# GpSimd centres most pieces of the third block's two layer norms, and VectorE finishes the last two pieces of the last one

## The diff under test

GpSimd gets a third task in each layer norm, after its sums: it subtracts the mean from pieces 1, 2 and 3 of `ln1`, and from pieces 1, 2, 4 and 5 of `ln2`. A new semaphore (`_pool_centre`) tells VectorE when a piece is centred. VectorE still centres piece 0 of both norms and piece 3 of `ln2`. The pieces of `ln2` are cut anew: 2, 4, 4, 2, 2 and 2 channel tiles in place of 4, 4, 4, 2 and 2. VectorE applies gain and bias to the last two of them (`dve_affine`, two `tensor_scalar` instructions for each piece), and SP waits for VectorE before it sends these two.

```diff
@@ -2766,15 +2766,18 @@
                     at(f"{name}_{n}", scratch + K * k, [P, T])
                     for k, n in enumerate(("acc", "acc2", "shift", "mu", "var", "std", "rstd")))
                 self.d, self.sq = at(f"{name}_d", space, [P, KT, T]), at(f"{name}_sq", space + 16 * K, [P, KT, T])
-                self.pieces = [(4 * q, 4 * q + 4) for q in range(4)] if dst is not None else [(0, 4), (4, 8), (8, 12), (12, 14), (14, 16)]
-                last = [f"{n}{q}" for q in range(len(self.pieces)) for n in (("aff", "hi") if dst is not None else ("aff",))]
+                self.pieces = [(4 * q, 4 * q + 4) for q in range(4)] if dst is not None else [(0, 2), (2, 6), (6, 10), (10, 12), (12, 14), (14, 16)]
+
+                self.by_pool, self.by_dve = ((1, 2, 3), ()) if dst is not None else ((1, 2, 4, 5), (4, 5))
+                last = [f"{n}{q}" for q in range(len(self.pieces)) if q not in self.by_dve for n in (("aff", "hi") if dst is not None else ("aff",))]
                 self.quarter, self.centred, self.squared = sem(name + "_quarter"), sem(name + "_centred"), sem(name + "_squared")
                 self.o = Steps(sem(name + "_pool"), ["sum", "squares"])
+                self.c = Steps(sem(name + "_pool_centre"), [f"cen{q}" for q in self.by_pool])
                 self.a = Steps(sem(name + "_act"), ["shift", "mu", "std"] + last)
                 if dst is not None:
-                    order = ["musq", "var", "mean", "cen0", "rstd", "nrm0", "cen1", "nrm1", "cen2", "lo0", "nrm2", "cen3", "lo1", "nrm3", "lo2", "lo3"]
+                    order = ["musq", "var", "mean", "cen0", "rstd", "nrm0", "nrm1", "lo0", "nrm2", "lo1", "nrm3", "lo2", "lo3"]
                 else:
-                    order = ["musq", "var", "mean", "cen0", "rstd", "nrm0"] + [f"{n}{q}" for q in range(1, len(self.pieces)) for n in ("cen", "nrm")]
+                    order = ["musq", "var", "mean", "cen0", "rstd", "nrm0", "nrm1", "cen3", "nrm2", "nrm3", "nrm4", "aff4", "nrm5", "aff5"]
                 self.v = Steps(sem(name + "_dve"), order)
                 self.p = Steps(sem(name + "_pe"), ["shift", "mean", "var"])
 
@@ -2806,6 +2809,9 @@
                     self.o.done(nc.gpsimd.tensor_tensor(self.acc[:], self.acc[:], self.d[:, kt], ALU.add), "sum")
                     pool.wait_ge(self.squared, kt + 1)
                     self.o.done(nc.gpsimd.tensor_tensor(self.acc2[:], self.acc2[:], self.sq[:, kt], ALU.add), "squares")
+                need(pool, self.v, "mean")
+                for q in self.by_pool:
+                    self.c.done(nc.gpsimd.tensor_tensor(self.part(q), self.part(q), self.over(self.shift[:], q), ALU.subtract), f"cen{q}")
 
             def dve_centred(self, v, kts):
 
@@ -2858,7 +2864,8 @@
             def act(self, act):
                 self.act_stats(act)
                 for q in range(len(self.pieces)):
-                    self.act_piece(act, q)
+                    if q not in self.by_dve:
+                        self.act_piece(act, q)
 
             def dve_stats(self, v):
                 need(v, self.a, "mu")
@@ -2876,8 +2883,14 @@
             def dve_centre(self, v, q):
                 self.v.done(nc.vector.tensor_tensor(self.part(q), self.part(q), self.over(self.shift[:], q), ALU.subtract), f"cen{q}")
 
+            def dve_affine(self, v, q):
+                need(v, self.v, f"nrm{q}")
+                for kt in range(*self.pieces[q]):
+                    last = nc.vector.tensor_scalar(self.x[:, kt], self.x[:, kt], col(self.g, kt), col(self.b, kt), ALU.mult, ALU.add)
+                self.v.done(last, f"aff{q}")
+
             def dve_scaled(self, v, q):
-                need(v, self.v, f"cen{q}")
+                need(v, self.c if q in self.by_pool else self.v, f"cen{q}")
                 self.v.done(nc.vector.tensor_tensor(self.part(q), self.part(q), self.over(self.rstd[:], q), ALU.mult), f"nrm{q}")
 
             def dve_lo(self, v, q):
@@ -2887,10 +2900,14 @@
 
             def dve(self, v):
                 self.dve_stats(v)
-                for q in range(len(self.pieces)):
-                    if q > 0:
-                        self.dve_centre(v, q)
+                self.dve_scaled(v, 0)
+                self.dve_scaled(v, 1)
+                self.dve_centre(v, 3)
+                self.dve_scaled(v, 2)
+                self.dve_scaled(v, 3)
+                for q in self.by_dve:
                     self.dve_scaled(v, q)
+                    self.dve_affine(v, q)
 
             def ready(self, pe, k):
                 need(pe, self.v, f"lo{2 * k + 1}")
@@ -3008,14 +3025,11 @@
             nc.vector.tensor_tensor(ln1.acc2[:], ln1.mu[:], ln1.rstd[:], ALU.mult).then_inc(raw_step, 1)
             ln1.dve_scaled(v, 0)
             split_lo(v, later[0])
-            ln1.dve_centre(v, 1)
             ln1.dve_scaled(v, 1)
             split_lo(v, later[1])
-            ln1.dve_centre(v, 2)
             ln1.dve_lo(v, 0)
             ln1.dve_scaled(v, 2)
             split_lo(v, later[2])
-            ln1.dve_centre(v, 3)
             ln1.dve_lo(v, 1)
             ln1.dve_scaled(v, 3)
             split_lo(v, later[3])
@@ -3061,7 +3075,7 @@
                 sp.wait_ge(lo_ready, u + 1 - RING)
                 sp.dma_start(raw[:, u % RING], stream[u]).then_inc(raw_in[u % RING], 16)
             for q, (a, z) in enumerate(ln2.pieces):
-                need(sp, ln2.a, f"aff{q}")
+                need(sp, ln2.v if q in ln2.by_dve else ln2.a, f"aff{q}")
                 sp.dma_start(out[:, a:z], X3[:, a:z]).then_inc(stored, 16)
             sp.wait_ge(stored, 16 * len(ln2.pieces))
 
```

## What the kernel has to compute

```python
def layer_norm(x, g, b):
    xf = x.astype(jnp.float32)
    mu = jnp.mean(xf, axis=-1, keepdims=True)
    var = jnp.mean(jnp.square(xf - mu), axis=-1, keepdims=True)
    y = (xf - mu) * lax.rsqrt(var + LN_EPS)
    return (y * g.astype(jnp.float32) + b.astype(jnp.float32)).astype(x.dtype)

def third_block(x, w_in, ...):
    ...
        mix = jnp.concatenate([y_conv, y_gla], axis=-1) @ w_out[l]
        x = layer_norm(DN_ALPHA * x + mix, ln1_g[l], ln1_b[l])
        ff = jnp.square(jax.nn.relu(x @ w_ff_up[l])) @ w_ff_down[l]
        x = layer_norm(DN_ALPHA * x + ff, ln2_g[l], ln2_b[l])
    return x
```

## Baseline

| | |
|---|---|
| time, median of 3 runs | 3536.31 us (3536.28 to 3538.65) |
| span of the profiled execution | 3532.7 us, 3.6 us under the median of the runs |
| PE, PEld busy | 3457.4 us (98%), 3149.3 us (89%) |
| DVE busy | 2423.5 us (69%) |
| ACT busy | 1642.1 us (46%) |
| POOL busy | 287.1 us (8%) |
| chain that ended last | PE 86%, DVE 9%, ACT 3%, issue 2% |
| stage from `ln1`'s statistics to the seventh weight tile of the feed-forward part | about 2798 to 2842 us from the span's start |
| last layer norm and its output | about 3513 us to the end |

### Its profile

The page is one execution under the profiler, slowest core; times in us unless marked ns, Lnnn a source line. Parts: engine busy times, 40 slices in busy tenths (PEclk is TensorE's granted clock), DMA queues, the critical chain, the costliest instruction groups (busy, mean ns, idle before and its releaser), DMA issues.

```text
span 3532.7 us, 74983 instructions
## 1 busy us (share of the span) xinstructions
PE 3457.4 (98%) x27870; PEld 3149.3 (89%) x27870; DVE 2423.5 (69%) x3490; ACT 1642.1 (46%) x2248; POOL 287.1 (8%) x358
## 2 busy tenths in 40 slices
PE   8999899999999999999999999999999999999998
PEld 8999888899988899999888888888899988888886
DVE  6987777755676577976756565677666875656566
ACT  6456333444544435754434443444444643434344
POOL 5000234200020000002000000020000200000002
PEclk9999999999999999999999999999999999999999
DMA  7444222255655555545555555555554555555564
GB/s 255 156 156 144 86 86 92 80 167 189 203 186 183 189 171 177 173 161 185 183 191 184 191 183 190 185 189 185 168 166 156 179 184 185 190 185 192 182 193 140
DMA packets 164985, 604.04 MB, mean 171 GB/s; under 512 B 18336, under 2 KB 18464, under 8 KB 164560
## 3 DMA queue, kind: packets, MB, share of 16 engines
q1 hardware_dynamic: 163584, 596.16, 52.1%
q10 hardware_dynamic: 1040, 3.16, 0.2%
q0 software_dynamic: 192, 2.23, 0.2%
HBM read 599.38 MB, written 2.10 MB: 170 GB/s over the span
## 4 chain that ended last, share of the span: by engine, by line
PE 86%; DVE 9%; ACT 3%; issue 2%; POOL 0%; DMA 0%; ACTq 0%; DVEq 0%; POOLq 0%
PE bank L362 33%; PE bank L365 16%; PE bank L341 11%; PE bank L342 10%; PE bank L343 10%; PE bank L1335 4%; DVE w_lo L330 3%; ACT w_hi L321 1%; POOL x_norm_acc L459 0%; DVE nrm_kk L1025 0%; DVE ff_s L2263 0%; DVE X L2877 0%; PE bank L834 0%; DVE X L2881 0%; PE bank L717 0%
## 5 line engine op out<-in xcount | busy, mean ns | idle before, releaser
L321 ACT ACTIVATE w_hi<-raw 128x1024 fp32r<-128x1024 f32 x1126 | 1157.6, 1053 | 834.3 <-PE bank L365 513.3
L330 DVE TENSOR_TENSOR w_lo<-raw,w_hi 128x1024 fp32r<-128x1024 f32 x1126 | 1349.9, 1236 | 100.3 <-ACT w_hi L321 100.1
L362 PE MATMUL bank<-hid,w_hi 128*128 128x512 f32 x2048 | 644.2, 396 | 1.4 <-DVE hid L2233 1.2
L362 PE MATMUL bank<-u,w_hi 128*128 128x512 f32 x1536 | 484.8, 397 | 2.5 <-DVE w_lo L330 2.0
L341 PE MATMUL bank<-hx,w_hi 128*128 128x256 f32 x1568 | 465.3, 297 | 11.8 <-DVE w_lo L330 11.8
L365 PEld LDWEIGHTS bank<-hid,w_lo 128*128 128x128 f32 x2048 | 384.7, 188 | 91.0
L343 PE MATMUL bank<-hx,w_lo 128*128 128x256 f32 x1568 | 444.7, 284 | 0.4 <-issue 0.4
L342 PE MATMUL bank<-hx,w_hi 128*128 128x256 f32 x1568 | 445.0, 284 | 0.0
L362 PE MATMUL bank<-xh,w_hi 128*128 128x512 f32 x1312 | 412.7, 396 | 3.4 <-DVE w_lo L330 3.1
L365 PE MATMUL bank<-hid,w_lo 128*128 128x256 f32 x2048 | 402.3, 278 | 0.0
L365 PEld LDWEIGHTS bank<-u,w_lo 128*128 128x128 f32 x1536 | 289.5, 188 | 69.2
(11 more groups left out here) (477 smaller groups left out, 5553.8 us busy)
## 6 DMA issues: line engine op xcount, KB each, us to landing
raw<-stream SPq DMA_DIRECT2D x1126, 512.0 KB, 4.1
x_raw<-xT SPq DMA_DIRECT2D x4, 512.0 KB, 7.3
mem_raw<-memT ACTq DMA_DIRECT2D x4, 512.0 KB, 9.8
x_res<-xT POOLq DMA_DIRECT2D x1, 2048.0 KB, 9.7
out<-X SPq DMA_DIRECT2D x3, 512.0 KB, 2.7
cst<-consts SPq DMA_DIRECT2D x1, 1504.0 KB, 13.3
out<-X SPq DMA_DIRECT2D x2, 256.0 KB, 2.2
w_sb<-w ACTq DMA_DIRECT2D x1, 384.0 KB, 5.8
```

Source lines behind the costliest of these rows:

```text
L321: nc.scalar.activation(w_hi[:, slot], raw[:, slot], ACT.Copy).then_inc(hi_ready, 1)
L330: nc.vector.tensor_tensor(w_lo[:, slot], raw[:, slot], w_hi[:, slot].bitcast(F), ALU.subtract).then_inc(lo_ready, 1)
L362: nc.tensor.matmul(bank[:], w_hi[:, slot, i], both(moving, kt), start=kt == 0, stop=False)
```

## Expected

PE, busy 98% of the span, was taken to bound the kernel. Feed-forward entry +3.9 us and last norm +1.6 us sum to +5.5 us on 3536.3 us: 3541.8 us, 0.16% slower, range 3537 to 3545.7 us.

## Timing with the edit

The edit hardly moved the run time (+0.16%).

The changed kernel takes 3542.64 us in the median (20 runs, 3539.04 to 3545.44), the kernel before 3536.3 us in runs beside it: 1.0016 times the time before, 95% interval 1.0010 to 1.0022. One of the 20 runs of the kernel before took 4183.82 us, and the ratio leaves it out. By the medians the change is 6.3 us or 0.18% slower. The ratio's interval does not hold 1, the ratio is inside the 0.2% of the forecast, and the median is 0.8 us above the 3541.8 us that were predicted.

What follows compares the result with a forecast made beforehand.

Steps and rivals of the forecast that it cites:

- Which place, and in what order: Feed-forward entry and last norm: only these change the time, with DVE and POOL running strictly in turn.
- Stage 1: From ln1's mu x mu to PE's first matmul of weight tile 8: 4.9 - 2.7 + 1.7 = +3.9 us.
- stage 2: From ln2's mu x mu to the span's end: turns and three sends due together make the last send +1.6 us.
- POOL's price: Both norms: GpSimd's centring of 1024 elements takes 2.4 us, or 2.28 us after the other engine's end.
- the rival that would have been slower beyond 0.2%: Both norms: GpSimd's centring costs more, 2.8 us for 1024 elements, giving +7.8 us, 3544.1 us; chance 18%.
- Idle time: Before raw tile 2: PE stands idle 4.9 us because DVE's w_lo comes late behind POOL's turns.
- The clock's +1.7: Behind PE's idle time at raw tile 2: lower granted clock costs 0.8 to 2.3 us, taken as +1.7.
- The cushion: PE's old waits before weight tiles 7 and 8, 2.70 us, vanish and come back whole: -2.7 us.
- this coupling: Later feed-forward tiles: w_hi waits for PE's use of earlier tiles and delays DVE; counted as no cost.
- the landing: End of the span: the time behind the last send's start was left unchanged, adding nothing.
- No clock loss: Behind raw tile 2: PE's clock stays up, +3.8 us instead of +5.5, 3540.1 us; chance 12%.
- no blocking: Both norms: DVE and POOL run side by side without turns, -5.7 us, 3530.6 us; chance 10%.

Runs made afterwards that it cites:

- the filled kernel: The changed kernel with 10 added matmuls of unused result in TensorE's idle time before raw tile 2: 3541.78 us, 1.0010 of the kernel before.
- the first norm's part alone: Kernel before with only GpSimd's centring of ln1 pieces 1, 2 and 3 added, last norm as before: 3540.74 us, ratio 1.0012.
- the memsets: The changed kernel with GpSimd's centring replaced by about equally long write-only instructions, its pieces left uncentred: 3533.6 us, 0.9989 of the kernel before.
- the recut alone: Kernel before with the last norm's new pieces and VectorE's affine step on the last two, VectorE centring all: 3535.94 us, ratio 1.0000.
- the two candidates: Kernel before with GpSimd centring only three channel tiles beside VectorE's reciprocal, in both norms or the last norm only: ratios 0.9998 and 0.9993.
- the kernel with small pieces: The changed kernel with GpSimd's centring cut into instructions of one channel tile each, 12 in each norm: 3540.04 us, 1.0014 of the kernel before.
- the kernel with GpSimd in the reciprocal: Kernel before with GpSimd centring only three channel tiles per norm beside VectorE's reciprocal, last norm's pieces recut: 3534.95 us, ratio 0.9998.
- the last norm alone in the reciprocal: Kernel before with GpSimd centring three channel tiles beside the reciprocal in the last norm only, its pieces recut: 3535.18 us, ratio 0.9993.

## Looking back

### Why the prediction was right

**Which place, and in what order.** Right. Stage 1 and stage 2 hold the whole difference, and DVE and POOL took turns through the sequence that was written down. The predicted ends of POOL's three and DVE's first `w_lo`, counted from mu x mu at 2798.03, lie within 0.2 us of the measured ones (11.74 us predicted for the `w_lo`, 11.63 measured).

**POOL's price.** 2.28 us for 1024 elements behind the other engine's end was taken, 2.26 measured; two full steps of 1.08 for DVE were measured as 1.07 and 1.08. Extrapolating from 256 and 272 elements held. The upper bound of 2.8 us, and with it the rival that would have been slower beyond 0.2%, did not come.

**Idle time and clock.** 4.9 us predicted; raw tile 2 in fact starts 4.7 us later behind mu x mu than before (11.68 against 6.97), 4.55 of them shown as idle time. The clock's +1.7 is 1.8 by the filled kernel. How much of the slow stretch falls into the idle time was a choice, 1.6 us, and two traces with the same idle time differ in it by a microsecond: 4.3 us of work ran at the lower clock in the changed kernel, 5.3 in the first norm's part alone, which is 0.5 us of stage 1. That 1.7 came out so near is in part luck. The rule in the Trainium skill (SBUF — State Buffer, Who interferes with whom) on a DVE instruction with two SBUF inputs against a GpSimd instruction that reads holds here at 768 and 1024 elements too, with a broadcast operand, and its other half, that GpSimd instructions which only write don't contend with these, is what the memsets show.

**The cushion.** The step that was off within stage 1. I let the 2.70 us come back whole, because DVE would be only 1.5 us late at tile 8. It was 4.1 us late there: w_hi of tiles 4 and 5 waited for PE's use of tiles 2 and 3, and DVE stood 1.15, 0.52 and 0.51 us for them. The prediction named this coupling and set it at nothing. PE was 0.40 us short at tile 8. It cost little, since PE's own lateness was nearly as large: 4.06 us for the stage against 3.9. Of DVE's 4.1 us, 1.8 came back when PE's clock was kept up (ten filling matmuls: tile 8 at 46.5 us, again with 0.40 us of wait before it), so the same slow stretch delayed both engines.

**Stage 2.** The turns and the three sends in a row gave 1.6 us up to the last send, as predicted. What failed is the term for what lies behind it: I left the landing unchanged, and it took 0.8 us more. From the start of the last send to the end of the span it was 3.2 us in all five kernels in which the last three sends start within 0.9 us, the one in which GpSimd only writes among them, and 2.4 to 2.8 us in the other seven. So it goes with how the sends crowd and not with GpSimd's reading. Crowding is not all of it, since the recut alone had 2.7 us with 2.1 us between its last two sends. Of the spans' 6.7 us against the 5.5 predicted, 0.8 is this term, 0.2 stage 1 and 0.2 the stretch before the first product. By the medians the change is 6.3 us; what the time has above the span was 0.4 us less after the change (3.2 us) than before (3.6), where the prediction took it to be the same.

**The rivals.** "No clock loss" is excluded by the windows of the changed kernel, "no blocking" by the stretched instructions and by the kernel in which GpSimd only writes. That kernel also shows that I priced "no blocking" too high, -5.7 us where it gave -3.5 by the medians: DVE waited 1.43 us for `w_hi` in stage 1, which fell by 1.5 us only, and in stage 2 the last send took 3.2 us to the end of the span, as in the changed kernel.

**Left open.** Whether any version with the whole computation beats the kernel before in time: the two candidates lie 0.6 and 2.9 us under the medians beside them, with intervals that hold no change. Open is also what decides whether the clock falls behind tile 8; that costs more than either stage gained.

### What to carry to other kernels

Before work is moved from VectorE to GpSimd to run beside it, look in the trace for a place where the two overlap already: if durations stretch there, the two will take turns, and the move costs GpSimd's time less VectorE's (2.3 us for 1.14 saved, here). Beside the reciprocal it was free here. One tensor input alone is no guarantee: in the kernel with small pieces, VectorE's first `tensor_scalar` of the last norm (one tensor and two columns, 256 elements, at 3532.37 us) overlapped GpSimd's last centring, which ended at 3532.91, and took 0.70 us where the one after it took 0.40. And a piece of work that is just in time, such as the `w_lo` with 0.1 us in hand, is worth more attention than the busiest engine: whatever is put in front of it becomes idle time of the bound engine, with the loss of clock on top.

### What I had not expected of the hardware

The clock's fall after a wait is not settled by the wait's length. Before weight tile 8 PE waited 1.97 us in the kernel before, with the clock at 1.00 in the window from 2840 to 2850 us; in the kernel with GpSimd in the reciprocal it waited 1.96 us at the same place, and that window reads:

```profile
2840.00:2850.00 10.00, 8.04 (x38) 6.76 (x37) 8.31 (x14) 6.18 (x10) 0.00 (x0) 0.83 0.50 148
```

By the two windows that is 3.4 us at half speed in one and none in the other. Such a stretch, at 45% of its time, costs about 1.5 us, and that is what the stretch from tile 8 to the second product took more, 675.19 us rather than 673.63. In the kernel with small pieces the wait at that place was 1.97 us as well, the same window shows 0.83, and the stretch took 675.17 us; with the recut alone and with the last norm alone in the reciprocal it was 1.97 us again, and the stretch took 673.62 and 673.61. The loss is more than the gain in either stage of the kernel in the reciprocal, and as large as the differences that these runs were to tell apart. What decides it is not shown.
